# The last down projection of a two-layer decoder trunk: plain parts first in each pair of output tiles

### What does this kernel compute?

```python
D_MODEL, SEQ, D_FF = 1024, 512, 2816

def conv_glu_ffn(xn, w_up, conv_w, conv_b, w_down):
    u = causal_dwconv3(xn @ w_up, conv_w) + conv_b
    gate, up = jnp.split(u, 2, axis=-1)
    return (jax.nn.silu(gate) * up) @ w_down

# in reference(), for both layers
x = x + conv_glu_ffn(rmsnorm(x, ffn_norm[layer]), ffn_w_up[layer], ffn_conv_w[layer],
                     ffn_conv_b[layer], ffn_w_down[layer])
```

### What does the change do?

In each pair TensorE takes the plain parts ahead of a and b (in the last pair upper alone is ahead; lower stays last). The ring places are given out in that order, so that c and d follow upper and lower into the first two places. The transfers, ScalarE's roundings and the rests follow the new order; the transfer of the next pair's upper waits for the rest of ac alone. VectorE makes all four sums of weights ahead of the first rest in pairs 1 and 2, adds the plain parts sooner, and takes the upper left corner later. The products, sums, transfers and sizes are the same.

```diff
--- before.py
+++ after.py
@@ -79,8 +79,8 @@
 
 HALVED = 7
 PAIRED = KT // 2 - 1
-FORMS = (("a", "b", "upper", "lower", "acd", "ac", "cd", "abcd", "d"),) * 2 + (
-    ("a", "b", "upper", "acd", "ac", "cd", "abcd", "d", "lower"),)
+FORMS = (("upper", "lower", "a", "b", "acd", "ac", "cd", "abcd", "d"),) * 2 + (
+    ("upper", "a", "b", "acd", "ac", "cd", "abcd", "d", "lower"),)
 SIDE = SEQ // 2
 
 
@@ -444,13 +444,13 @@
             slots, found = (0, 1, 2, 3), {}
             for pair in range(1, PAIRED + 1):
                 s0, s1, s2, s3 = slots
-                order = (("a", s0), ("b", s1), ("upper", s2), ("lower", s3), ("c", s2), ("d", s3))
+                order = (("upper", s0), ("lower", s1), ("a", s2), ("b", s3), ("c", s0), ("d", s1))
                 if pair == PAIRED:
-                    order = (("a", s0), ("b", s1), ("upper", s2), ("d", s3), ("c", s2), ("lower", s2))
+                    order = (("upper", s0), ("d", s1), ("a", s2), ("b", s3), ("c", s0), ("lower", s0))
                 for name, s in order:
                     loads[s] += 1
                     found[pair, name] = (s, 16 * loads[s])
-                slots = (s2, s0, s1, s3)
+                slots = (s0, s2, s3, s1)
             return found
 
         raw_place = raw_slots()
@@ -565,7 +565,7 @@
             def rest_made(pair, name):
                 sp.wait_ge(s_lo, form_unit(pair, name) + 1)
 
-            for s, name in enumerate(("a", "b", "upper", "lower")):
+            for s, name in enumerate(("upper", "lower", "a", "b")):
                 sp.wait_ge(s_lo, U_DOWN1 + RING + s + 1)
                 piece_load(1, name)
             for pair in range(1, PAIRED + 1):
@@ -577,14 +577,14 @@
                 store(2 * pair - 2)
                 store(2 * pair - 1)
                 if pair < PAIRED:
+                    rest_made(pair, "ac")
+                    piece_load(pair + 1, "upper")
                     sp.wait_ge(s_v, sum_ready(pair, "abcd"))
-                    rest_made(pair, "ac")
+                    piece_load(pair + 1, "lower" if pair + 1 < PAIRED else "d")
+                    rest_made(pair, "abcd")
                     piece_load(pair + 1, "a")
+                    rest_made(pair, "d")
                     piece_load(pair + 1, "b")
-                    rest_made(pair, "abcd")
-                    piece_load(pair + 1, "upper")
-                    rest_made(pair, "d")
-                    piece_load(pair + 1, "lower" if pair + 1 < PAIRED else "d")
                 else:
                     rest_made(pair, "ac")
                     piece_load(pair, "lower")
@@ -625,7 +625,7 @@
             rests(U_QKV, U_WO, QKV)
             rests(U_WO, U_DOWN1, FULL)
             rests(U_DOWN1, U_FORM, DOWN)
-            for name in ("a", "b", "upper", "lower"):
+            for name in ("upper", "lower", "a", "b"):
                 u, src = form_unit(1, name), form_source(1, name)
                 n = src.shape[1]
                 pool.wait_ge(s_hi, u + 1)
@@ -850,39 +850,39 @@
                 ahead(U_DOWN1, 0, 3, DOWN)
                 round_t(1)
                 ahead(U_DOWN1, 1, 0, DOWN)
+                round_form(1, "upper")
                 low_copies(2)
+                round_form(1, "lower")
+                round_t(2)
                 round_form(1, "a")
-                round_t(2)
+                low_copies(3)
                 round_form(1, "b")
-                low_copies(3)
-                round_form(1, "upper")
                 round_t(3)
-                round_form(1, "lower")
                 for pair in range(1, PAIRED):
+                    round_form(pair, "acd")
+                    round_form(pair, "ac")
                     if pair > 1:
                         act.wait_ge(s_x, tiles + 2 * pair - 1)
                     else:
                         act.wait_ge(s_tlo, 4 * len(T_GROUPS))
                     keep_sum(pair, "a", kept_up[:])
-                    round_form(pair, "acd")
-                    round_form(pair, "ac")
                     round_form(pair, "cd")
                     round_form(pair, "abcd")
                     if pair > 1:
                         act.wait_ge(s_x, tiles + 2 * pair)
                     keep_sum(pair, "acd", kept_left)
                     round_form(pair, "d")
-                    round_form(pair + 1, "a")
+                    round_form(pair + 1, "upper")
                     act.wait_ge(s_upper, pair)
                     keep_sum(pair, "cd", kept_up[:])
-                    round_form(pair + 1, "b")
-                    round_form(pair + 1, "upper")
                     if pair + 1 < PAIRED:
                         round_form(pair + 1, "lower")
+                    round_form(pair + 1, "a")
+                    round_form(pair + 1, "b")
+                round_form(PAIRED, "acd")
+                round_form(PAIRED, "ac")
                 act.wait_ge(s_x, tiles + 2 * PAIRED - 1)
                 keep_sum(PAIRED, "a", kept_up[:])
-                round_form(PAIRED, "acd")
-                round_form(PAIRED, "ac")
                 round_form(PAIRED, "cd")
                 round_form(PAIRED, "abcd")
                 act.wait_ge(s_x, tiles + 2 * PAIRED)
@@ -1411,41 +1411,38 @@
 
             def last_pair(pair):
                 if pair > 1:
-                    rest_form(pair, "lower")
-                    upper_left(pair)
+                    rest_form(pair, "b")
+                for name in ("cd", "ac", "acd", "abcd"):
+                    weight_sum(pair, name)
+                rest_form(pair, "acd")
+                plain_added(pair, "upper")
+                rest_form(pair, "ac")
+                plain_added(pair, "lower")
+                rest_form(pair, "cd")
+                upper_left(pair)
+                rest_form(pair, "abcd")
+                rest_form(pair, "d")
+                rest_form(pair + 1, "upper")
+                dve.wait_ge(s_upper, pair)
+                lower_right(pair)
+                rest_form(pair + 1, "lower" if pair + 1 < PAIRED else "a")
+                upper_right(pair)
+                rest_form(pair + 1, "a" if pair + 1 < PAIRED else "b")
+                lower_left(pair).then_inc(s_x, 1)
+
+            def very_last_pair(pair):
                 for name in ("cd", "ac", "acd"):
                     weight_sum(pair, name)
                 rest_form(pair, "acd")
-                rest_form(pair, "ac")
                 weight_sum(pair, "abcd")
-                if pair == 1:
-                    upper_left(pair)
-                dve.wait_ge(s_upper, pair)
                 plain_added(pair, "upper")
-                rest_form(pair, "cd")
-                plain_added(pair, "lower")
-                rest_form(pair, "abcd")
-                rest_form(pair, "d")
-                rest_form(pair + 1, "a")
-                lower_right(pair)
-                rest_form(pair + 1, "b")
-                upper_right(pair)
-                rest_form(pair + 1, "upper")
-                lower_left(pair).then_inc(s_x, 1)
-
-            def very_last_pair(pair):
-                for name in ("cd", "ac", "acd"):
-                    weight_sum(pair, name)
-                upper_left(pair)
-                rest_form(pair, "acd")
-                weight_sum(pair, "abcd")
                 rest_form(pair, "ac")
                 rest_form(pair, "cd")
-                dve.wait_ge(s_upper, pair)
-                plain_added(pair, "upper")
+                upper_left(pair)
                 rest_form(pair, "abcd")
                 rest_form(pair, "d")
                 rest_form(pair, "lower")
+                dve.wait_ge(s_upper, pair)
                 lower_right(pair)
                 upper_right(pair)
                 link(lower_left(pair))
@@ -1860,17 +1857,17 @@
                     else:
                         pe.wait_ge(s_plain, 2 * (pair - 2) + n + 1)
 
+                plain_free(0)
+                plain_tiles(pair, "upper", plain_bank[0])
+                if pair < PAIRED:
+                    plain_free(1)
+                    plain_tiles(pair, "lower", plain_bank[1])
                 if pair > 1:
                     pe.wait_ge(s_kept_sum, copies)
                 halved(pair, "a", chain_bank, hidden_parts(0, 0), True)
                 if pair > 1:
                     pe.wait_ge(s_joined, joins - 1)
                 halved(pair, "b", right_bank, hidden_parts(1, 0), True)
-                plain_free(0)
-                plain_tiles(pair, "upper", plain_bank[0])
-                if pair < PAIRED:
-                    plain_free(1)
-                    plain_tiles(pair, "lower", plain_bank[1])
                 pe.wait_ge(s_kept_sum, copies + 1)
                 pe.wait_ge(s_tlo, 4 * len(T_GROUPS))
                 halved(pair, "acd", chain_bank, t_parts(N2), False)
```

### What did one profiled run look like?

The page is one execution under the profiler, slowest core; times in us unless marked ns, Lnnn a source line. Parts: engine busy times, 40 slices in busy tenths (PEclk is TensorE's granted clock), DMA queues, the critical chain, the costliest instruction groups (busy, mean ns, idle before and its releaser), DMA issues.

```text
span 1109.2 us, 15801 instructions
## 1 busy us (share of the span) xinstructions
PE 1100.0 (99%) x5272; PEld 939.4 (85%) x5272; DVE 685.6 (62%) x1202; ACT 526.2 (47%) x852; POOL 430.3 (39%) x201
## 2 busy tenths in 40 slices
PE   9999999999999999999999999999999999999998
PEld 7888888888888888889999999888888888887887
DVE  6787775545454542125788888878645454569776
ACT  6233444444444432324777778644544444446332
POOL 4345534443534355443233233144543535335000
PEclk9999999999999999999999999999999999999999
DMA  7233323323222243333222323132323222223441
GB/s 267 77 114 97 114 76 97 111 86 103 95 95 88 62 113 97 94 98 114 76 77 84 102 91 96 50 111 80 131 81 108 94 95 95 78 64 84 127 124 55
DMA packets 46844, 108.21 MB, mean 98 GB/s; under 512 B 4656, under 2 KB 20272, under 8 KB 46800
## 3 DMA queue, kind: packets, MB, share of 16 engines
q1 hardware_dynamic: 44320, 103.37, 29.5%
q10 hardware_dynamic: 2480, 4.27, 1.4%
HBM read 105.48 MB, written 2.15 MB: 97 GB/s over the span
## 4 chain that ended last, share of the span: by engine, by line
PE 90%; DVE 6%; DMA 1%; issue 1%; ACT 1%; POOLq 0%; POOL 0%; DVEq 0%; SPq 0%; ACTq 0%
PE bank L1643 17%; PE bank L1641 17%; PE bank L1642 17%; PE spt L1643 5%; PE spt L1642 5%; PE spt L1641 5%; PE bank L1900 4%; PE bank L1902 4%; PE bank L1901 4%; PE bank L1831 2%; PE obank L2003 2%; PE spt L1985 1%; PE bank L1833 1%; PE spt L1974 1%; PE spt L1975 1%
## 5 line engine op out<-in xcount | busy, mean ns | idle before, releaser
L602 POOL TENSOR_TENSOR wl<-raw,wh 128x1024 fp32r<-128x1024 f32 (+2 forms) x190 | 417.1, 2201 | 580.9 <-ACT wh L643 580.7
L1642 PE MATMUL bank<-xl,wh 128*128 128x512 f32 x776 | 301.9, 389 | 0.0
L1641 PE MATMUL bank<-xh,wh 128*128 128x512 f32 x776 | 301.9, 389 | 0.0
L1643 PE MATMUL bank<-xh,wl 128*128 128x512 f32 x776 | 301.9, 389 | 0.0
L643 ACT ACTIVATE wh<-raw 128x1024 fp32r<-128x1024 f32 (+2 forms) x190 | 182.9, 966 | 83.3 <-PE spt L1643 62.7
L1250 DVE TENSOR_TENSOR work<-bank,rstd 128x512 f32<-128x512 f32 x88 | 60.5, 691 | 217.9 <-PE bank L1643 217.8
L1642 PEld LDWEIGHTS bank<-xl,wh 128*128 128x128 f32 x776 | 145.6, 188 | 30.5
L1641 PEld LDWEIGHTS bank<-xh,wh 128*128 128x128 f32 x776 | 145.6, 188 | 30.2
L1643 PEld LDWEIGHTS bank<-xh,wl 128*128 128x128 f32 x776 | 145.6, 188 | 30.1
L1641 PE MATMUL spt<-both_parts,wh 128*128 128x512 f32 x324 | 126.2, 389 | 1.3 <-POOL wl L632 1.3
L1643 PE MATMUL spt<-both_parts,wl 128*128 128x512 f32 x324 | 126.1, 389 | 0.0
(11 more groups left out here) (250 smaller groups left out, 1539.7 us busy)
## 6 DMA issues: line engine op xcount, KB each, us to landing
raw<-w_up SPq DMA_DIRECT2D x88, 512.0 KB, 3.3
raw<-w_qkv SPq DMA_DIRECT2D x32, 384.0 KB, 3.4
raw<-w_down SPq DMA_DIRECT2D x20, 384.0 KB, 3.1
raw<-w_in SPq DMA_DIRECT2D x14, 512.0 KB, 3.3
raw<-w_down SPq DMA_DIRECT2D x20, 320.0 KB, 2.9
raw<-w_down SPq DMA_DIRECT2D x12, 448.0 KB, 3.7
raw<-w_out SPq DMA_DIRECT2D x8, 512.0 KB, 3.2
work<-bias_rows ACTq DMA_DIRECT2D x16, 256.0 KB, 3.9
```

The source lines that it names most:

```text
L602: nc.gpsimd.tensor_tensor(wl[s][:, 0:n], raw[s][:, 0:n], plain(wh[s][:, 0:n]), ALU.subtract).then_inc(s_lo, 1)
L1641: mm(dst, wh[s][:, w], hi, start=first, stop=False)
L1642: mm(dst, wh[s][:, w], lo, start=False, stop=False)
L1643: return mm(dst, wl[s][:, w], hi, start=False, stop=last)
```

### What were the times without the change?

| what | us |
|---|---|
| median of 3 runs | 1110.89 (1110.7 to 1111.28) |
| the profiled execution | 1111.03 |
| its span | 1109.2 |
| TensorE (PE) busy | 1100.0 (99%) |
| VectorE (DVE) busy | 685.6 (62%) |
| ScalarE (ACT) busy | 526.2 (47%) |
| GpSimd (POOL) busy | 430.3 (39%) |

### What did the forecast say?

TensorE bounds the kernel, idling for split weights: waits of 1.1, 1.3 and 2.2 us, about 4.7, plus 0.9 us of drains, up to 5.6 us. Counting 4.9 as won: 1110.9 - 4.9 = 1106.0 us, range 1104.8 to 1108.8.

### Did it help?

Run time went down by 0.56%.

The changed kernel takes 1104.51 us (median of six runs, 1104.34 to 1104.99) against 1110.66 us for the kernel before in the same comparison (1110.46 to 1111.28): ratio 0.9944, 95% interval 0.9932 to 0.9957, or 6.15 us less. The profiled execution has a span of 1103.2 us, where it was 1109.2.

A forecast was written before the change was run, and what follows sets the result against it.

The forecast's parts named there:

- discount: VectorE's new order in pair 1: tight, cd may keep a little wait, so 4.9 us of 5.6 us counted as won.
- price per stall: TensorE's stalls in the last down projection: each also costs about 0.15 us of drained pipeline, six about 0.9 us.
- The main cause: Last down projection, pair 1: earlier c lets sums start near 1024 us, not 1030; acd ready about when TensorE comes, 1032.
- GpSimd's waits: TensorE's waits before pair 1's b and upper part, 2.4 us, go because plain parts first give rests 5.6 us and more.
- The wait in a later pair: Third of VectorE's waits, some 0.9 us, must be in a later pair; the last pair's wait should go.
- The way to the slow side: Early upper rounding delays ScalarE's copies; TensorE held before acd, ac, cd in three pairs, 0.8 us each: 1113.5 us; slower 0.06.

### Why the prediction had the direction and the causes, but gave too small a gain

The forecast was 1106.0 us, 1104.8 to 1108.8; measured were 1104.51 us, 6.15 us less than before instead of 4.9, just below the range. Of the 1.5 us between forecast and time, about 0.7 are a discount that was not needed, 0.5 a price per stall that was too low, and 0.2 the time of before, 1110.9 in the forecast and 1110.66 in the comparison.

**The main cause, as forecast: c and d are in the ring soon enough for acd.** Before, c's transfer was issued at 1023.63 us and d's at 1026.18, VectorE sat idle for 5.8 us and began the weight sums at 1029.99 us, and acd started at 1035.73. After, they are issued at 1013.06 and 1016.63, the sums start at 1024.08, directly behind the hidden sums, and acd starts at 1031.56 when TensorE comes to it. With these transfers alone held back to the old times, in the new order, TensorE idled 4.95 us before acd, more than the 3.8 us of all its waits of pair 1 before, and the kernel took 1112.95 us against 1110.87 for the kernel before; with the 1.9 us taken off that came from a lower clock, an estimate, that is about 1111.1 us, nothing gained. With the transfers held back to 1023.1 us it took 1109.6 us, part of that from the lower clock too, to 1021.1 us 1105.56, and to 1019.7 us 1104.86 against 1104.59 of the changed kernel on that chip. So within the new order the sooner transfers are necessary for the gain. What they would gain in the old order, and what VectorE's new order adds, no run shows.

Two readings on the way to this cause were wrong. The forecast took the transfer at 1026.18 us for c's; it is d's, which waits for the rest of the lower part, and c's was issued at 1023.63. The first sum needs both, so it did hang on the transfer at 1026.18. And c was forecast 11 us ahead of acd; it was issued 18.5 us ahead (1013.06 and 1031.56). Neither number entered the sum.

**GpSimd's waits go, as forecast, but they were not a gain of their own.** The forecast added 2.4 us of waits for GpSimd's rests and 2.2 us for VectorE's and gave the first to TensorE's order alone. They add up in the end, because the change removes both. But the first lay ahead of acd, whose weights depended on the late transfers: without the sooner transfers a TensorE that no longer waits for GpSimd only comes to acd sooner and waits there, the 4.95 us above.

**The wait in a later pair** was put at about 0.9 us, from a difference of two rows. It was there, 0.93 us before acd of the last pair, and is gone. With c held back in every pair until the rest of b was made, a stall of 0.70 us came back at that place.

**One step that failed, by 0.5 us: what a stall costs beyond its idle time.** It was estimated as 0.15 us of drained pipeline, 0.9 us for six, 5.6 us in all. The matmul starts in the trace of before are 6.09 us too far apart at the six stalls, of which 4.70 us are idle time; that leaves 1.39 us, or 0.23 us for each. The drain (0.39 us of a matmul whose successor would start after 0.23) is 0.16 of it; the rest is the first matmul after a stall, which lasts 0.47 to 0.50 us instead of 0.39 and holds up the next by 0.07 to 0.10. One stall made by hand, by rounding the upper part later, confirmed the size: 0.67 us idle, 0.90 us lost at the starts. The Trainium skill, page "TensorE: Matmul & The Clock Gate", section "Step-by-step: what each phase is for", says that in a stream the drain of one matmul overlaps the fill of the next, which an isolated one can't have; by that rule a stall pays the drain once, and the trace agrees for the 0.16 us. The slow first matmul stands in other traces as well: 0.47 us in the run with the later rounding, and 0.50 us after a stall of 0.81 us.

**The other step that failed, by 0.7 us: the discount.** Of the 5.6 us, 0.7 were taken off because VectorE's new order seemed tight in pair 1, with acd ready "about when TensorE comes to it" and perhaps a wait left before cd. All that acd needs was ready at 1029.95 us, and TensorE came at 1031.56: 1.6 us of slack. The rest of cd was ready at 1033.20 us, and TensorE came at 1036.47. With the sums of weights started 1.0 us later, by a later transfer, TensorE still did not wait; with 2.25 us it waited 0.81. Nothing had to be taken off: 1110.66 - 6.09 = 1104.6 us, measured 1104.51.

**The way to the slow side did not open.** It supposed that rounding the upper part early would hold up ScalarE's copies and so VectorE's hidden sums. The hidden sums ended and the weight sums started at about 1024.1 us with the early rounding and at 1025.1 with the late one, where the kernel took 1105.72 us. The price of this way does not add up as written either: 0.8 us for each of three pairs are 2.4 us, so 1113.3 us and not 1113.5, and 0.8 us before each of nine products would be 7.2 us.

### What carries over to other kernels?

In this kernel two waits of the limiting engine lay one behind the other on the way to the same late input, and with only the first removed its time moved into the second. Where a trace shows such a pair, find the transfer that the input hangs on and ask which buffer must come free for it. Putting the long products that need nothing new (here 5.4 us each) ahead of the short ones did both here: it freed the place early and gave the other rests time. Price a stall by the distance of the starts of its neighbours, not by the idle time alone; and before discounting a gain for a tight helper, compare when the input is ready with when the engine arrives.

### What did the runs show of the hardware that was not expected?

A long wait of TensorE can cost its clock as well. In the kernel before the longest idle time in this stage was 1.35 us, and the granted clock stayed at 1.00 (2.4 GHz); so it did with one stall of 0.81 us. With c and d of pair 1 fetched at about 1023 us TensorE idled 3.12 us, and the profile shows 0.50 (1.2 GHz) in the windows 1034 to 1040 us, with matmul pairs at 0.64 us instead of 0.35, and with c and d as late as in the kernel before, 4.95 us of idle time, the same from 1034 us to about 1040.9. The stall of 3.12 us of idle time and the slow matmuls behind it cost about 5 us together in the median (1109.6 against 1104.5 us). Two of its ten runs had a mean granted clock of 1.000 and were 3.3 and 4.1 us over the changed kernel; all ten spread over 3.5 us, where those of the changed kernel spread over 0.65. The Trainium skill, page "TensorE: Matmul & The Clock Gate", section "What's actually happening", says that a clock gate lets through all or half of the pulses according to how busy the array has just been. The trace agrees: it shows the same two levels, half after the idle time, and full again with the matmuls that followed it.

The releaser that the profile names can be a near tie. In the three runs in which late transfers made TensorE wait it names ScalarE's copy of a's bank (rstd, L841 to L843) as what ended the wait before acd, not the transfer: that copy stands behind the roundings of acd and ac in ScalarE's order, which wait for the same sums, and ends 0.1 us after acd's rest. The transfer that started it all stands only in the row of VectorE's first sum, several steps back.
